# Attention scores of two heads issued together, and a new order of units and exponentials around them, in a two-block transformer kernel

**Profile.** One profiled execution on the slowest core, in us unless ns is written; L12 is line 12 of the kernel. 1 busy time (PEld: TensorE's weight loads), 2 busy tenths in 40 slices (PEclk: granted clock), 3 DMA queues, 4 the chain that ended last, 5 costly groups with the idle time before them and its releaser, 6 DMA issues.

```text
span 2339.2 us, 33200 instructions
## 1 busy us (share of the span) xinstructions
PE 1901.6 (81%) x12667; PEld 1350.6 (58%) x12667; DVE 969.1 (41%) x1348; ACT 696.5 (30%) x963; POOL 42.7 (2%) x68
## 2 busy tenths in 40 slices
PE   6896656665566556556699999999999999999999
PEld 4774111111121111111499987799989998879997
DVE  3574000000000000000366676776767667776665
ACT  4332000000000000000344455454454435544444
POOL 0000000000000000000000010000000001000000
PEclk8997877877777777787899999999999999999999
DMA  9767999999999999999756653445545475344552
GB/s 369 256 246 321 429 428 429 428 429 428 428 428 429 429 428 428 428 428 429 296 163 208 215 180 123 166 145 185 192 144 198 162 244 180 127 141 164 181 185 84
DMA packets 174813, 660.73 MB, mean 282 GB/s; under 512 B 10052, under 2 KB 108141, under 8 KB 143733
## 3 DMA queue, kind: packets, MB, share of 16 engines
q1 hardware_dynamic: 171980, 654.12, 72.2%
q10 hardware_dynamic: 2376, 3.03, 0.6%
q0 software_dynamic: 352, 2.11, 0.2%
HBM read 656.60 MB, written 2.64 MB: 282 GB/s over the span
## 4 chain that ended last, share of the span: by engine, by line
PE 56%; DMA 36%; DVE 4%; ACT 2%; issue 1%; ACTq 0%; DVEq 0%; POOL 0%; POOLq 0%; SPq 0%; PEldq 0%; PEld 0%
PE PS L1883 44%; DMA turned_and_rows<-in_w_down_e 12%; DMA turned_and_rows<-in_w_gate_e 12%; DMA turned_and_rows<-in_w_up_e 11%; PE PS L1845 3%; PE PS L1598 2%; DVE arena L208 2%; DVE units L208 1%; PE PS L1865 1%; DMA ring<-in_w_ada 1%; PE PS L1567 1%; DVE hn L208 1%; ACT units L208 1%; PE PS L2009 1%; ACT arena L208 1%
## 5 line engine op out<-in xcount | busy, mean ns | idle before, releaser
L208 DVE TENSOR_TENSOR units<-ring,units 128x1024 fp32r<-128x1024 f32 (+2 forms) x416 | 505.8, 1216 | 173.4 <-ACT units L208 146.2
L208 ACT ACTIVATE units<-ring 128x1024 fp32r<-128x1024 f32 (+2 forms) x416 | 438.1, 1053 | 448.7 <-PE PS L1883 421.2
L1883 PE MATMUL PS<-hT_split,units 128*128 128x256 f32 x4416 | 545.4, 283 | 1.7 <-DVE hT_split L208 1.7
L1883 PEld LDWEIGHTS PS<-hT_split,units 128*128 128x128 f32 x4416 | 541.1, 192 | 9.8 <-issue 2.6
L208 DVE SCALAR_TENSOR_TENSOR arena<-arena,PS 128x512 f32<-128x512 f32 (+1 forms) x54 | 41.4, 767 | 795.9 <-ACT arena L208 511.0
L208 ACT ACTIVATE arena<-PS 32x256 f32<-32x256 f32 (+4 forms) x135 | 66.9, 496 | 945.3 <-PE PS L1853 314.8
L1883 PE MATMUL PS<-units,hT_split 128*128 128x512 f32 (+2 forms) x1248 | 285.5, 387 | 4.5 <-DVE hT_split L208 2.4
L1883 PEld LDWEIGHTS PS<-units,hT_split 128*128 128x128 f32 x1248 | 231.9, 190 | 49.8 <-issue 5.1
L1883 PE MATMUL PS<-units,hid_split 128*128 128x512 f32 x1056 | 255.4, 391 | 0.0
L1883 PEld LDWEIGHTS PS<-units,hid_split 128*128 128x128 f32 x1056 | 192.9, 188 | 36.7
L1845 PE MATMUL PS<-moe_ring,arena 128*32 128x512 f32 x768 | 126.8, 794 | 97.1 <-DMA moe_ring<-in_w_gate_e 52.8
(11 more groups left out here) (208 smaller groups left out, 1248.9 us busy)
## 6 DMA issues: line engine op xcount, KB each, us to landing
ring<-in_ffn_wi SPq DMA_DIRECT2D x88, 1024.0 KB, 5.5
ring<-in_w_gate_e SPq DMA_DIRECT2D x24, 2048.0 KB, 35.8
moe_ring<-in_w_up_e SPq DMA_DIRECT2D x24, 2048.0 KB, 36.0
ring<-in_w_down_e SPq DMA_DIRECT2D x24, 2048.0 KB, 35.6
moe_ring<-in_w_gate_e SPq DMA_DIRECT2D x24, 2048.0 KB, 35.7
ring<-in_w_up_e SPq DMA_DIRECT2D x24, 2048.0 KB, 36.7
moe_ring<-in_w_down_e SPq DMA_DIRECT2D x24, 2048.0 KB, 36.8
ring<-in_ffn_wo SPq DMA_DIRECT2D x44, 1024.0 KB, 5.0
```

The source lines that it names most:

```text
L208: return instruction(*args, **kwargs)
L1883: passes = [mm(out, lhs[i], rhs[j], start=start and i + j == 0, stop=stop and i == 1, **flags) for i, j in ((0, 0), (0, 1), (1, 0))]
```

**Starting point.**

- time, median of 3 runs: 2344.09 us (2341.22 to 2344.29)
- the profiled execution's own time: 2341.2 us
- its span in the trace: 2339.2 us
- TensorE busy: 1901.6 us (81%)
- VectorE busy: 969.1 us (41%)
- ScalarE busy: 696.5 us (30%)
- mean DMA rate over the span: 282 GB/s
- chain that ended last: PE 56%, DMA 36%, DVE 4%, ACT 2%

**Computes.**

```python
# first block: attention in three dilations, merged; the kernel does it as one 256x256 score
# matrix a head with a bias that holds distance and the log of the count
results = [dilated_attention(qh, kh, vh, w, d, slopes) for (w, d) in DILATED_CONFIGS]
y_att = jnp.sum(mix_w[..., None] * outs, axis=0)
y_ret = jax.nn.silu(rg) * bidirectional_retention(rq, rk * RET_QK_DIM ** -0.5, rv, fwd, bwd)
mixed = jnp.concatenate([y_ret, y_att], axis=-1) @ w_out
# second block: causal window of 128, in two blocks of 128 queries (256 and 128 keys)
logits = jnp.einsum('bnqkgd,bnskd->bnkgqs', qb, kk)
logits = jnp.where(valid[None, :, None, None], logits + bias, -jnp.inf)
m = jnp.maximum(jnp.max(logits, axis=-1, keepdims=True), sink)
pr = jnp.exp(logits - m)
denom = jnp.sum(pr, axis=-1, keepdims=True) + jnp.exp(sink - m)
out = jnp.einsum('bnkgqs,bnskd->bnqkgd', pr / denom, vv)
mixed = jax.nn.sigmoid(ga) * yA + jax.nn.sigmoid(gb) * yB     # ga, gb: products with w_in
```

**Patch.** In the second block the scores of heads 2p and 2p+1 are issued together, alternating between the two 64-row halves and two PSUM banks, and the transposes of both heads follow together in the same two banks. So the scores of the next pair come behind both copies of this pair. The gate units between them are laid out anew: three before a pair's turn, one behind it. In the first block the scores of heads 2+3, 4+5 and 6+7 are issued together, units 14 and 15 (last half of the retention columns) are split before the exponentials and scores of the later heads, and a group of ada products moves from head 4 to head 5.

```diff
@@ -710,7 +710,7 @@
                 S["skew_written"], 16)
-            first_hi(*range(8, 14))
+            first_hi(*range(8, 16))
 
...
@@ -732,19 +732,24 @@
             att_exp(1)
-            for h in range(ATT_H):
+            att_copy(0)
+            first_hi(16, 17)
+            att_copy(1)
+            act.wait_ge(S["piece_done"], 4)
+            activation(qkT.rearrange("p a n -> p (a n)"), two_banks(0), ACT.Copy).then_inc(S["cols_copied"], 1)
+            att_exp(2)
+            first_hi(18, 19)
+            att_exp(3)
+            for h in range(2, ATT_H, 2):
                 att_copy(h)
+                if h == 6:
+                    gate_tanh(0)
+                att_copy(h + 1)
                 if h + 2 < ATT_H:
                     att_exp(h + 2)
-                if h == 1:
-                    act.wait_ge(S["piece_done"], 4)
-                    activation(qkT.rearrange("p a n -> p (a n)"), two_banks(0), ACT.Copy).then_inc(S["cols_copied"], 1)
-                if h < 3:
-                    first_hi(14 + 2 * h, 15 + 2 * h)
-                if h == 5:
+                    att_exp(h + 3)
+                if h == 4:
                     first_hi(20, 21, 22, 23)
-                if h == 6:
-                    gate_tanh(0)
 
...
@@ -930,7 +935,7 @@
                         act.wait_ge(S["sw_av"], l * SW_H + h - 1)
-                    activation(sw_pT[:, h % 2, :], PS[:, 1, 0:3 * P], ACT.Copy).then_inc(S["sw_pT"], 1)
+                    activation(sw_pT[:, h % 2, :], PS[:, h % 2, 0:3 * P], ACT.Copy).then_inc(S["sw_pT"], 1)
 
...
@@ -948,26 +953,44 @@
                 sw_exp(0)
-                for h in range(SW_H):
-                    sw_copy(h)
-                    if h == 6:
-                        halves_hi(stage_units(OFF_WA, 2, 0, 2), D, before, layer_fills)
-                        act.wait_ge(S["branch_T"], 2 * l + 1)
-                        activation(a_split[:, 0, :, :].rearrange("p k n -> p (k n)"), two_banks(4), ACT.Copy).then_inc(
-                            S["branch_hi"], 1)
-                    if h + 1 < SW_H:
-                        sw_exp(h + 1)
-                    if h < 6:
-                        piece_hi(6 + h // 2, 2 * (h % 2), 2 * (h % 2) + 2)
-                    if h < 2:
-                        ml_exp(2 * h)
-                        ml_exp(2 * h + 1)
-                    if h in (0, 2, 4):
-                        gate_piece(h // 2)
-                    if h == 6:
-                        act.wait_ge(S["sink_arg"], l + 1)
-                        activation(sw_stat[:, 2, :, :], sw_stat[:, 2, :, :], ACT.Exp).then_inc(S["sink_exp"], 1)
-                        gate_piece(3)
+                sw_exp(1)
+                piece_hi(6, 0, 2)
+                sw_copy(0)
+                sw_copy(1)
+                ml_exp(0)
+                ml_exp(1)
+                gate_piece(0)
+                piece_hi(6, 2, 3)
+                sw_exp(2)
+                ml_exp(2)
+                ml_exp(3)
+                piece_hi(6, 3, 4)
+                sw_exp(3)
+                piece_hi(7, 0, 2)
+                sw_copy(2)
+                sw_copy(3)
+                gate_piece(1)
+                piece_hi(7, 2, 3)
+                sw_exp(4)
+                piece_hi(7, 3, 4)
+                sw_exp(5)
+                piece_hi(8, 0, 2)
+                sw_copy(4)
+                sw_copy(5)
+                gate_piece(2)
+                piece_hi(8, 2, 3)
+                sw_exp(6)
+                piece_hi(8, 3, 4)
+                sw_exp(7)
+                halves_hi(stage_units(OFF_WA, 2, 0, 2), D, before, layer_fills)
+                act.wait_ge(S["branch_T"], 2 * l + 1)
+                activation(a_split[:, 0, :, :].rearrange("p k n -> p (k n)"), two_banks(4), ACT.Copy).then_inc(
+                    S["branch_hi"], 1)
+                sw_copy(6)
+                sw_copy(7)
+                act.wait_ge(S["sink_arg"], l + 1)
+                activation(sw_stat[:, 2, :, :], sw_stat[:, 2, :, :], ACT.Exp).then_inc(S["sink_exp"], 1)
+                gate_piece(3)
                 halves_hi(stage_units(OFF_WA, 2, 2), D, before, layer_fills)
...
@@ -1090,10 +1113,11 @@
             att_scores(1)
+            first_lo(14, 15)
             for h in range(2, 6):
                 att_scores(h)
-                if h < 5:
-                    first_lo(10 + 2 * h, 11 + 2 * h)
+                if h < 4:
+                    first_lo(12 + 2 * h, 13 + 2 * h)
             dve.wait_ge(S["late_full"], 112)
...
@@ -1382,8 +1406,8 @@
                         dve.wait_ge(S["sw_t"], l * SW_H + h - 1)
-                    stt(sw_s[:, h % 2, 0:TOK], PS[:, 0, 0:TOK], DH ** -0.5, band[:, h, :], ALU.mult, ALU.add)
-                    stt(sw_s[:, h % 2, TOK:3 * P], PS[:, 0, TOK:3 * P], DH ** -0.5, band[:, h, P:TOK],
+                    stt(sw_s[:, h % 2, 0:TOK], PS[:, h % 2, 0:TOK], DH ** -0.5, band[:, h, :], ALU.mult, ALU.add)
+                    stt(sw_s[:, h % 2, TOK:3 * P], PS[:, h % 2, TOK:3 * P], DH ** -0.5, band[:, h, P:TOK],
                         ALU.mult, ALU.add)
...
@@ -1411,8 +1435,9 @@
                 sw_scores(0)
-                piece_rest(5, 2)
+                piece_rest(5, 2, 3)
                 sw_scores(1)
+                piece_rest(5, 3, 4)
                 for h in range(ML_H):
...
@@ -1424,22 +1449,22 @@
                 ml_weight(1)
-                piece_rest(6, 2, 4)
+                piece_rest(6, 2, 3)
+                sw_scores(3)
+                piece_rest(6, 3, 4)
+                ml_weight(2)
+                ml_weight(3)
                 dve.wait_ge(S["mo"], l + 1)
...
                     stt(mo[:, t, :], mo[:, t, :], 1.0, p_("ml_gain"), ALU.add, ALU.mult)
-
-                sw_scores(3)
-                ml_weight(2)
-                ml_weight(3)
                 piece_rest(7, 0, 2)
...
                 ml_rows(0)
-                piece_rest(7, 2, 4)
-
+                piece_rest(7, 2, 3)
                 sw_scores(5)
+                piece_rest(7, 3, 4)
                 ml_rows(1)
...
@@ -1447,10 +1472,11 @@
                 sw_scores(6)
-                piece_rest(8, 2, 4)
+                piece_rest(8, 2, 3)
                 dve.wait_ge(S["head_roots"], l + 2)
...
                 tt(sq, sq, mo, ALU.mult).then_inc(S["branch"], 1)
+                piece_rest(8, 3, 4)
 
...
@@ -1698,7 +1724,8 @@
                 att_turn(h)
-                if h + 2 < ATT_H:
+                if h % 2 == 1 and h + 2 < ATT_H:
+                    att_s(h + 1)
                     att_s(h + 2)
...
@@ -1719,8 +1746,8 @@
                     ret_s(1)
+                elif h == 5:
                     ada_products(16, 4)
-                elif h == 5:
                     for g in (2, 3):
...
@@ -2063,12 +2090,24 @@
                 last.then_inc(S["heads_T"], 1)
-                def sw_s_(h):
-                    lo, g = 64 * (h % 2), h // (SW_H // SW_KV)
-                    q_h, k_h = sqT[lo:lo + 64, h // 2, :], skT[lo:lo + 64, g, :]
-                    mm(PS[:, 0, 0:TOK], q_h[:, P:TOK], k_h, start=True, stop=True)
-                    mm(PS[:, 0, TOK:3 * P], q_h[:, 0:P], k_h[:, 0:P], start=True, stop=True).then_inc(
-                        S["sw_sc"], 1)
+                def sw_s_(pair):
+                    if pair > 0:
+                        pe.wait_ge(S["sw_pT"], l * SW_H + 2 * pair)
+                    g = 2 * pair // (SW_H // SW_KV)
+                    for rows, keys, at in ((slice(P, TOK), slice(0, TOK), 0), (slice(0, P), slice(0, P), TOK)):
+                        for odd in range(2):
+                            lo = 64 * odd
+                            last = mm(PS[:, odd, at:at + keys.stop], sqT[lo:lo + 64, pair, rows], skT[lo:lo + 64, g, keys],
+                                      start=True, stop=True)
+                            if at == TOK:
+                                last.then_inc(S["sw_sc"], 1)
+
+                def sw_turn(pair):
+                    for h in (2 * pair, 2 * pair + 1):
+                        pe.wait_ge(S["sw_p"], l * SW_H + h + 1)
+                        for at in (0, P, TOK):
+                            last = nc.tensor.transpose(PS[:, h % 2, at:at + P], sw_s[:, h % 2, at:at + P], ident)
+                        last.then_inc(S["sw_t"], 1)
 
...
@@ -2079,8 +2118,10 @@
 
-                def gate_half(j, half):
-                    piece(5 + j, z_rows(2, 0, 512), 2 * half, 2 * half + 2)
+                def gate_units(j, first, last):
+                    if j > 0 and first == 0:
+                        pe.wait_ge(S["g_copied"], 8 * l + 2 * j)
+                    piece(5 + j, z_rows(2, 0, 512), first, last)
 
...
@@ -2124,55 +2165,42 @@
                 pe.wait_ge(S["mva"], l + 1)
-                piece(5, z_rows(2, 0, 512), 0, 1)
+                gate_units(0, 0, 1)
                 pe.wait_ge(S["sqT"], l + 1)
...
                 pe.wait_ge(S["exp_minus_m"], l + 1)
-                sw_s_(0)
```

(50 more changed lines are left out.)

**Forecast.** The prediction took TensorE to set the pace where the change acts, with a chain of waits along it in the second block. 2344 - 8 (first block) - 5 (second block) = 2331 us, with 8 in 10 for 2323 to 2340.

**After the run.** Run time stayed within half a per cent, down by 0.16%.

The changed kernel takes 2340.56 us (median of 17 runs); the kernel before takes 2344.09 us (median of 17). The ratio is 0.9984, with a 95% interval from 0.9976 to 0.9992: 3.5 us faster, where 13 were forecast, and 0.56 us above the stated range. One of the 17 executions of the changed kernel was a slow one (2427.07 us at a granted clock of 0.78); the ratio leaves it out. The profiled execution took 2342.55 us, with a span of 2340.8 us.

A forecast was written before the change was run, and what follows sets the result against it.

The forecast's parts named there:

- the stated range: Whole kernel: 2323 to 2340 us, given 8 in 10, around a forecast of 2331 us.
- 8 of the 13 us: First block's heads: gains summed to about 9.8 us, of which the prediction took 8.
- that gap of 5.3 us should close: First block: TensorE's stand until 87.56 us goes once units 14 and 15 are split ahead of head 0's exponentials.
- pairs wait for two exponentials and the ada weights must come earlier: First block: the reason given for taking 8 us of a sum of about 9.8 us.
- the 9.8 us of the sum: First block: 5.3 us gap closed, some 1.5 us on the 48 products, 3 us from three more pairs.
- Some 1.5 us come back: First block: without the pause, the 48 products behind the gap take 5.94 us, not 7.49 us.
- Scores in pairs: First block: three more pairs save about 1 us each; second block: four pairs save 3.4 us a layer.
- That a shift passes whole to the experts: Expert stage: buffers are full from 212 to 224 us and wait for TensorE, so a shift passes nearly whole.
- The second block: Second block's heads: 3.4 us a layer saved by pairs, 1 us allowed against it; net 2.4 us, twice, about 5 us.
- The stall that the moved branch transposes open: Second block, last pair: its transposes and products no longer cover a copy and a subtraction; 1 us a layer allowed.
- The strongest way to the other side: Eight turns wait 2 us each while the first block's gap only moves: about 2353 us; slower by over 0.2%: 0.06.
- eight slow turns: Each turn needs both heads' scores and exponentials from VectorE and ScalarE in series; each might wait 2 us.

**Why the prediction was wrong: a gap closed behind which the next load wasn't there.**

**The main cause.** The first block's part gave nothing that could be measured: alone it took 2342.84 us against 2342.11 us (ratio 1.0002, 0.9991 to 1.0013), where the prediction took 8 of the 13 us from it. The change removed a wait of 5.3 us at 82 us and opened one of 7.7 us at 94 us. In ScalarE's program the copies of the retention values' first units now stood ahead of a copy and an exponential that TensorE needs, and the weights for them, issued at 78.74 us, landed at 96.5 us. ScalarE stood for 13.98 us. With these copies alone moved behind the exponential, TensorE had no wait ahead of head 2's transposes, the expert products started 8.9 us earlier (the load landed 2.9 us earlier in that execution, so the order's share is smaller), and the kernel took 2335.98 us, 4.6 us below the changed one by the medians and 2.8 us by the ratios (0.9972 and 0.9984).

**Why the weights were late.** Beside them ran the write of a bias table to HBM, 1.57 MB in 1032 packets, issued by ScalarE at 58 us and in flight until about 95 us. With 15/16 of it left out the same load, issued at 78.40 us, was in use at 83.60 us; the 1 MB weight transfers of the stretch had medians of 4.7 and 6.1 us and not 14.8 and 14.7 us; and the kernel took 2330.53 us (ratio 0.9936, where the changed kernel has 0.9984). That two issuing engines don't buy separate bandwidth is what the Trainium skill says in "DMA: Bandwidth & Descriptors", section "Issuing engines are not separate DMA queues": such transfers run on the same 16 DMA engines and interleave. The trace agrees: the write held 24.8% of the 16 engines' time from 58 to 97 us. Moving the write to 142 us freed this load too, but there it held back the modulation rows (10.59 us and not 1.75 us), and the kernel took 2348.05 us (ratio 1.0021).

**The step that failed.** The prediction said "with units 14 and 15 split ahead of head 0's exponentials, that gap of 5.3 us should close", and took the sum from it with 2 us off for "pairs wait for two exponentials and the ada weights must come earlier". The gap did close, and a wait of 7.7 us took its place, so the 8 us measured as nothing. The prediction asked only of units 14 and 15 whether something holds them, and not of units 16 and 17 (the first of the retention values), which the same edit had moved ahead of head 1's copy. The row to look at was that transfer's time to land: two such 1 MB loads issued between 50 and 110 us had a median of 12.3 us in the kernel before (17.9 us for the one issued while the bias write ran), against 5.5 us for the 1 MB loads of the second block. The rest of the 8 us stood on that load: with the bias write cut to 1/16 the expert products started 9.5 us before those of the kernel before, close to the 9.8 us of the sum. (Whether the kernel before would gain by that cut too wasn't run.)

**The clock, first block.** "Some 1.5 us come back" was right in place: the 48 products behind the old gap fell from 7.49 us (granted clock 0.77) to 5.99 us. The new gap took more away again: the 24 products behind it took 8.17 us at a clock of 0.68, where with the copies moved or the write cut they took 5.70 and 5.74 us at full clock. So 7.7 + 2.4 = 10.1 us was lost against the 9.8 us that the prediction had added up.

**Scores in pairs.** Right. In the first block a pair takes 1.07 us to the next start, as one head did; in the second 0.85 us. The Trainium skill, "TensorEngine Tiling (Array Packing)", section "Theoretical Speedup", gives up to 2x for a contraction of 64 rows or less. The trace agrees with 2x, 1.70 us for two heads before and 0.85 us for a pair.

**That a shift passes whole to the experts.** Right: with the bias write cut, the experts started 11.0 us earlier and the span was 11.5 us shorter.

**The second block.** Predicted 5 us, and measured, with that part alone, 1.9 us (2340.20 against 2342.11 us; ratio 0.9992, 0.9981 to 1.0002). The mechanism was right and one term was mis-sized. The stall that the moved branch transposes open was put at 1 us a layer; the last pair's waits were 0.64 + 1.83 us in layer 0 and 1.01 + 2.11 us in layer 1, against about 0.57 us before, so 1.9 and 2.6 us more, 4.5 us where 2 were allowed. The traces bear the small gain out: less the steps of TensorE's clock, the two layers took 1169.1 us before and 1167.5 us in the changed kernel, 1.6 us less; the paired scores save 6.8 us, so some 5.2 us went into stalls, of which 0.7 us wasn't located. That 24 products behind the longer wait took 7.39 us and not 5.96 us is the clock (0.76) and doesn't follow from the wait alone: with the second block's part alone they took 5.95 us behind a wait as long (2.12 us). ScalarE idled 5.05 us ahead of head 7's exponential and only then copied the next units, in the way of the branch's copy. With these copies ahead of that exponential and the branch transposes ahead of the last turn, the heads' ends took 3.5 us less than with the second block's part alone, clock steps aside, and the kernel took 2337.13 us (ratio 0.9955).

**The strongest way to the other side.** It named the right mechanism, that "the first block's gap only moved behind another wait", but tied it to eight slow turns. It happened without them.

Open: where the rest of the 3.5 us comes from. The parts alone give 0 and 1.9 us, with intervals that reach some 2.5 us to each side, and the traces give 1.6 us for the second block. The kernel before itself took 2344.09, 2342.11 and 2346.91 us in three sets of runs, so a difference of 2 us between sets says little.

**What to carry to other kernels.**

When an edit moves work forward on an engine that runs in order, check for every piece moved, and for the next one in line, when its data lands, by the time from issue to landing in that stretch and not by the kernel's usual one. Put what depends on a load behind what others wait for, as long as the load isn't sure to be there. A background write of little volume can make the weights beside it take two to three times as long; before you move it, see what short and urgent transfers run where it goes. And where transposes are moved out of a place, count what they covered.

**What the runs showed of the hardware.**

- A small transfer can suffer beside a larger one: the 8 KB write of the modulation rows took 1.75 us without it and 10.59 us beside the 1.57 MB bias write.
- TensorE's clock adds or takes microseconds where the work is the same. In the changed kernel the granted clock from the last expert weights to behind the second block's first 48 products was 0.93 of full speed (full is 2.4 GHz, the lower level 1.2 GHz). In the kernel with the copies of units 16 and 17 moved it was 0.62, and the same work took 28.2 us (1130.24 to 1158.39) and not 22.0 us (1139.06 to 1161.05):

```profile
1139.00:1162.00 23.00, 16.49 (x116) 12.55 (x116) 13.87 (x17) 15.12 (x25) 4.25 (x7) 0.93 0.64 218
```

```profile
1130.00:1159.00 29.00, 23.27 (x114) 16.24 (x114) 14.21 (x17) 15.11 (x25) 3.55 (x7) 0.62 0.50 172
```

The 96 products at about 1499 us took 22.05 us in the kernel before and, at a granted clock of 0.93, 23.63 us in the changed one, after the same short waits. The same second-block code took 1172.1 to 1172.2 us for its two layers in three of these traces and 1167.4 to 1167.5 us in two; the two were those that had lost 2.4 and 6.2 us to the clock ahead of the layers. So in a single trace most of an 8.8 us gain can vanish in such a step. The profiled execution of the changed kernel has a longer span (2340.8 us) than that of the kernel before (2339.2 us) while its median is lower: its experts start 1.5 us later, and in the layers it saves 1.6 us of work and loses 1.4 us more to the clock.
